# An unused tensor of 32 bytes ahead of the shared SBUF region of a two-block transformer kernel

## The chip, the cores and the metric

The kernel runs on one core of a Trainium2 chip. The metric is the device time of one execution in microseconds; the kernel before has a median of 802.84 us over three runs.

## What is computed

256 rows of a width of 1024 go through two transformer blocks, all in float32. The reference, cut to its frame:

```python
def first_block(x, c, ...):
    mod = silu(c) @ w_ada + b_ada                    # 1024 x 6144
    sh1, sc1, g1, sh2, sc2, g2 = split(mod, 6)
    h = rmsnorm(x, gain0) * (1 + sc1) + sh1
    y = token_mixer(h, w_in, w_out, sinks, bias_hb)  # 8 causal heads, 8 heads with a window of 128,
    x = x + g1 * rmsnorm(y, gain1)                   # and a bias by distance for each head
    h = rmsnorm(x, gain2) * (1 + sc2) + sh2
    y = square(relu(h @ w1 + b1)) @ w2 + b2          # hidden width 4096
    return x + g2 * rmsnorm(y, gain3)

def second_block(x, ...):
    h = x + mixer_block(rms_norm(x), ...)            # four branches of width 256: conv, gated mixing,
    return h + swiglu(rms_norm(h), ...)              # stick-breaking and forgetting attention; hidden 2816
```

## The kernel before, in words

Every engine has its program written out by hand, and semaphores join them. The weights stream through in units of 128 x 1024 floats (512 KB). SP loads unit after unit into a ring of slots in the tensor `raw`; ACT rounds a unit to the matmul's format into `wh` (L591), DVE writes the remainder `raw - wh` into `wl` (L955), and PE multiplies three times for each product: high by high, low by high, high by low. Where the weights are the stationary operand and 256 columns of the activations move, the three are L1335 to L1337; where activations are stationary and 512 columns of the weights move, they are L1343 to L1345. The activations are held transposed and split in the same way, in `xT`, in `hid` (the hidden layer of a feed-forward part) and in `yT` (the outputs of the four branches).

In the first 130 us or so there are two more slots for incoming units, `raw_more`, and 40 units of `w_ada` are mixed into the stream: DVE multiplies these with `cT` and adds them up in `ada_sum` (L1033); eight later units of `w_ada` go through `rows_tmp` into `G2` (L1141). After the units `w_in` 5 and 17 SP also issues eight loads each of `dbias`, the bias by distance of the 16 heads: each load fills 16 partitions with 8 heads x 1024 bytes, from a table in HBM in which the source steps back one element from partition to partition:

```python
for g in range(P // COPIES):
    sp.dma_start(dbias[COPIES * g:COPIES * (g + 1), heads, :],
                 bass.AP(tensor=bias_dram.tensor, offset=P - 1 - COPIES * g + N_MOBA * half * COPIES * DIST,
                         ap=[[DIST - 1, COPIES], [COPIES * DIST, N_MOBA], [1, ROWS]]))\
        .then_inc(bias_loaded[half], 16)
```

SP's queue is worked in order, so a weight unit that is issued behind such a burst comes behind it. (DIST is 384, ROWS 256, COPIES 16.)

Attention in the first block: PE multiplies qT and kT into a bank (L1476, L1481), DVE adds dbias (L1070, L1072), ACT takes the exponentials, PE transposes the probabilities and multiplies them by `vall` (L1507, L1508). In the second block `score` uses the same lines for fT, cumq and cumk. L963 and L964 split a transposed result into `xT` or `yT`.

SBUF is laid out in the order of allocation, each tensor rounded up to a multiple of 32 bytes in each partition. After the tensors that live through the whole kernel comes one region that three sets share in turn, each starting at the same byte:

```python
with ExitStack() as s1:
    hid = sb("hid", [P, D_FF // P, 2 * ROWS], f32r, s1)
with ExitStack() as s2:
    qT = sb("qT", [P, 8, ROWS], f32, s2)
```

The second set goes on with kT, vall, dbias, ada_sum and raw_more; the third is yT, sig, gu, vn, yb, svq, fkv, fsq, sbT, cbc, xcp (2 x 258 floats), fT, cumq and cumk. In the built program the region starts at byte 152544.

Of the kernel before, what the change touches and what calls it, by code (L numbers as in the profile page):

```python
# [26 lines left out]
P = 128  # L27
# [150 lines left out]
def build_program(nc, a):  # L178
# [25 lines left out]
    with ctx:  # L204
        def sb(name, shape, dt=f32, scope=ctx):
            return scope.enter_context(nc.sbuf_tensor(name, shape, dt))
# [65 lines left out]
        fx_ms = sb("fx_ms", [P, RT, 8])  # L272
        fx_rstd = sb("fx_rstd", [P, RT, 8])
        gqs = sb("gqs", [P, 1])

        with ExitStack() as s1:
            hid = sb("hid", [P, D_FF // P, 2 * ROWS], f32r, s1)
# [1495 lines left out]
```

## Time and profile before

| | |
|---|---|
| runs | 801.65, 802.84, 805.12 us; median 802.84 us |
| profiled execution | span 807.2 us from first to last instruction, mean granted clock 0.972; its time around the span isn't given |
| busy | PE 93%, weight loads 80%, DVE 62%, ACT 54%, POOL 5% of the span |
| DMA | 150.50 MB, mean 186 GB/s |
| chain that ended last | PE 77%, DVE 8%, DMA 8%, ACT 4% |

The span is that of one execution under the profiler; the runs are timed without it. A share of busy time says how much of the span an engine had an instruction in hand. The chain is followed back from the last instruction to what released it at each step.

### The profile page before, as it was taken

How to read it: one execution, taken by the hardware profiler on the slowest of the kernel's cores; microseconds unless marked ns; L12 is line 12 of the kernel's file. 1: busy time of each engine (PE TensorE's matmuls, PEld its weight loads, DVE VectorE, ACT ScalarE, POOL GpSimd, SP SyncE). 2: the span in 40 equal slices, each digit the busy share in tenths (PEclk: the TensorE clock that was granted, in tenths of full speed). 3: DMA queues.
4: the chain of work that ended last, by engine and by line, in shares of the span. 5: the costliest groups of instructions: out<-in, count | busy, mean ns of one | idle time of the engine just before them, and what ended most of it. 6: DMA issues, size and time to landing. Idle time of an engine off the chain costs nothing.

```text
span 807.2 us, 12596 instructions
## 1 busy us (share of the span) xinstructions
PE 751.0 (93%) x4414; PEld 643.8 (80%) x4414; DVE 504.2 (62%) x720; ACT 437.7 (54%) x680; POOL 44.3 (5%) x77
## 2 busy tenths in 40 slices
PE   0499989969999999997999999999897999999998
PEld 0498856659999887775989777777687999999886
DVE  6868488577778744348747564755656666556443
ACT  0644567666666433345654677654546666665331
POOL 3100100010000100005102000000000000000000
PEclk9899979979999999999999999999997999999999
DMA  8999966317777655443665554534444666665551
GB/s 313 342 294 349 264 228 196 104 56 233 225 216 258 228 189 183 149 138 104 204 190 156 164 175 117 175 126 136 154 127 131 182 184 181 180 183 191 199 182 53
DMA packets 137166, 150.50 MB, mean 186 GB/s; under 512 B 6163, under 2 KB 111782, under 8 KB 137128
## 3 DMA queue, kind: packets, MB, share of 16 engines
q1 hardware_dynamic: 135278, 145.28, 59.2%
q10 hardware_dynamic: 1852, 4.75, 1.6%
q8 instruction: 22, 0.36, 0.2%
q14 instruction: 14, 0.11, 0.0%
HBM read 148.57 MB, written 1.44 MB: 186 GB/s over the span
## 4 chain that ended last, share of the span: by engine, by line
PE 77%; DVE 8%; DMA 8%; ACT 4%; issue 3%; POOL 0%; SPq 0%; POOLq 0%; DVEq 0%; ACTq 0%
PE acc L1343 13%; PE acc L1345 12%; PE acc L1344 12%; PE acc L1335 10%; PE acc L1336 10%; PE acc L1337 10%; DMA raw<-in_w_in 4%; DMA raw<-in_w_ada 3%; DVE wl L955 2%; PE aux L1324 2%; PE aux L1507 1%; ACT wh L591 1%; DMA raw<-in_w_out 1%; DVE ada_sum L1033 1%; PE aux L1481 1%
## 5 line engine op out<-in xcount | busy, mean ns | idle before, releaser
L955 DVE TENSOR_TENSOR wl<-raw,wh 128x1024 fp32r<-128x1024 f32 x217 | 266.4, 1233 | 185.7 <-ACT wh L591 184.8
L591 ACT ACTIVATE wh<-raw 128x1024 fp32r<-128x1024 f32 x217 | 228.2, 1057 | 144.5 <-PE acc L1345 114.5
L1335 PE MATMUL acc<-xT,wh 128*128 128x256 f32 x792 | 227.8, 288 | 6.3 <-DVE xT L985 4.1
L1336 PE MATMUL acc<-xT,wh 128*128 128x256 f32 x792 | 226.9, 286 | 0.0
L1337 PE MATMUL acc<-xT,wl 128*128 128x256 f32 x792 | 226.8, 286 | 0.0
L1335 PEld LDWEIGHTS acc<-xT,wh 128*128 128x128 f32 x792 | 155.0, 196 | 8.7 <-issue 7.1
L1336 PEld LDWEIGHTS acc<-xT,wh 128*128 128x128 f32 x792 | 155.0, 196 | 0.1
L1337 PEld LDWEIGHTS acc<-xT,wl 128*128 128x128 f32 x792 | 154.9, 196 | 0.0
L1343 PE MATMUL acc<-wh,xT 128*128 128x512 f32 (+1 forms) x272 | 110.6, 407 | 4.5 <-DVE xT L977 2.4
L1345 PE MATMUL acc<-wh,xT 128*128 128x512 f32 (+1 forms) x272 | 105.8, 389 | 0.0
L1344 PE MATMUL acc<-wl,xT 128*128 128x512 f32 (+1 forms) x272 | 105.8, 389 | 0.0
L1343 PE MATMUL acc<-wh,hid 128*128 128x512 f32 x216 | 86.1, 399 | 0.0
L1345 PE MATMUL acc<-wh,hid 128*128 128x512 f32 x216 | 85.6, 396 | 0.0
L1344 PE MATMUL acc<-wl,hid 128*128 128x512 f32 x216 | 85.6, 396 | 0.0
L1343 PEld LDWEIGHTS acc<-wh,xT 128*128 128x128 f32 x272 | 52.0, 191 | 21.9 <-issue 9.2
L1345 PEld LDWEIGHTS acc<-wh,xT 128*128 128x128 f32 x272 | 52.0, 191 | 11.0
L1344 PEld LDWEIGHTS acc<-wl,xT 128*128 128x128 f32 x272 | 52.1, 192 | 9.0 <-issue 0.2
L1343 PEld LDWEIGHTS acc<-wh,hid 128*128 128x128 f32 x216 | 40.7, 188 | 12.6 <-issue 3.0
L1345 PEld LDWEIGHTS acc<-wh,hid 128*128 128x128 f32 x216 | 40.7, 188 | 9.9
L1344 PEld LDWEIGHTS acc<-wl,hid 128*128 128x128 f32 x216 | 40.7, 188 | 9.6
L1033 DVE SCALAR_TENSOR_TENSOR ada_sum<-raw,cT,ada_sum 128x1024 f32<-128x1024 f32 x27 | 34.6, 1283 | 6.3 <-DMA raw<-in_w_ada 5.5
L1324 PE MATMUL aux<-ident,rows_tmp 128*128 128x128 f32 x80 | 14.8, 350 | 18.7 <-DVE rows_tmp L968 12.4
(254 smaller groups left out, 729.5 us busy)
## 6 DMA issues: line engine op xcount, KB each, us to landing
raw<-in_w_in SPq DMA_DIRECT2D x66, 512.0 KB, 3.7
raw<-in_w SPq DMA_DIRECT2D x64, 512.0 KB, 4.1
raw<-in_w_ffn_in SPq DMA_DIRECT2D x44, 512.0 KB, 3.9
raw<-in_w_ada SPq DMA_DIRECT2D x27, 512.0 KB, 7.1
raw<-in_w_ffn_out SPq DMA_DIRECT2D x22, 512.0 KB, 3.2
raw_more<-in_w_ada SPq DMA_DIRECT2D x13, 512.0 KB, 8.7
raw<-in_w_out SPq DMA_DIRECT2D x13, 512.0 KB, 4.3
rows_tmp<-in_w_ada ACTq DMA_DIRECT2D x8, 512.0 KB
```

Of the source, the lines that this page charges most:

```text
L591: A(wh[:, s, :], raw_unit, ACT.Copy).then_inc(rounded, 1)
L955: V.tensor_tensor(wl[:, s, :], raw_slot(r), wh[:, s, :].bitcast(f32), ALU.subtract).then_inc(split_ready, 1)
L1033: V.scalar_tensor_tensor(out=sums, in0=raw_slot(place % FIRST_RING), scalar=cT[:, kt:kt + 1], in1=sums, op0=ALU.mult, op1=ALU.add).then_in ...
L1324: return mm(out, in_, ident[0:n, 0:n], start=True, stop=True, is_transpose=True)
L1335: mm(bank[:, 0:ROWS], wh[:, s, w], hi, start=(kt == 0), stop=False)
L1336: mm(bank[:, 0:ROWS], wh[:, s, w], lo, start=False, stop=False)
L1337: ins = mm(bank[:, 0:ROWS], wl[:, s, w], hi, start=False, stop=(kt == KT - 1))
L1343: mm(bank, hi, wh[:, s, cols], start=first, stop=False)
L1344: mm(bank, hi, wl[:, s, cols], start=False, stop=False)
L1345: return mm(bank, lo, wh[:, s, cols], start=False, stop=last)
L1481: last = mm(bank[:, 128:384], q[:, P:ROWS], k, start=True, stop=not more)
L1507: mm(bank[o:o + HD, 0:ROWS], v[:, 0, :], probsT[:, b, 0:ROWS], start=True, stop=False)
```

## The change

It allocates one tensor of 8 floats (32 bytes) in each partition behind `gqs`, the last of the lasting tensors. Nothing reads or writes it. The shared region starts at byte 152576 in the changed program. No instruction is added, removed or moved to another place in its engine's order.

```diff
@@ -272,6 +272,7 @@
         fx_ms = sb("fx_ms", [P, RT, 8])
         fx_rstd = sb("fx_rstd", [P, RT, 8])
         gqs = sb("gqs", [P, 1])
+        hid_align = sb("hid_align", [P, 8])
 
         with ExitStack() as s1:
             hid = sb("hid", [P, D_FF // P, 2 * ROWS], f32r, s1)
```

## Rows read from the trace of the kernel before

**Rows 1.** The page's head and part 1, TensorE: busy us, share, instructions.
```profile
span 807.2 us, 12596 instructions
...
PE 751.0 (93%) x4414; PEld 643.8 (80%) x4414; DVE 504.2 (62%) x720; ACT 437.7 (54%) x680; POOL 44.3 (5%) x77
```

**Rows 2.** The page, part 4: the chain that ended last, by engine.
```profile
PE 77%; DVE 8%; DMA 8%; ACT 4%; issue 3%; POOL 0%; SPq 0%; POOLq 0%; DVEq 0%; ACTq 0%
```

**Rows 3.** Groups by line and shape: busy us, mean ns; idle before, releaser.
```profile
L1345 PE MATMUL acc<-wh,xT 128*128 128x512 f32 x256 | 101.4, 396 | 0.0
...
L1345 PE MATMUL acc<-wh,hid 128*128 128x512 f32 x216 | 85.6, 396 | 0.0
```

**Rows 4.** Tiles raw and raw_more, 0 to 155 us: ns min/median/max, starts.
```profile
L1033 DVE SCALAR_TENSOR_TENSOR ada_sum<-raw,cT,ada_sum x27: 1277/1283/1286, 5.4 to 131.5; 128x1024 f32<-128x1024 f32 x27
L591 ACT ACTIVATE wh<-raw x19: 1047/1060/1065, 39.9 to 153.8; 128x1024 fp32r<-128x1024 f32 x19
...
L1033 DVE SCALAR_TENSOR_TENSOR ada_sum<-raw_more,cT,ada_sum x13: 1276/1283/2818, 12.6 to 127.3; 128x1024 f32<-128x1024 f32 x13
L591 ACT ACTIVATE wh<-raw_more x9: 1046/1059/1062, 32.8 to 150.6; 128x1024 fp32r<-128x1024 f32 x9
```

**Rows 5.** L1141 in the groups by shape; L963 by tile, ns min/median/max.
```profile
L1141 DVE SCALAR_TENSOR_TENSOR G<-rows_tmp,cT,G 128x1024 f32<-128x1024 f32 x8 | 10.2, 1278 | 0.0
...
L963 DVE CAST xT<-aux x8: 417/424/426, 106.7 to 155.7; 128x256 fp32r<-128x256 f32 x8
L963 DVE CAST yT<-aux x6: 415/425/425, 452.2 to 568.3; 128x256 fp32r<-128x256 f32 x6
```

**Rows 6.** Tiles kT and fT: the same matmul, ns min/median/max.
```profile
L1481 PE MATMUL aux<-kT,qT x32: 376/378/632, 74.0 to 147.4; 64*128 64x256 f32 x32
...
L1481 PE MATMUL aux<-fT x8: 374/376/378, 516.8 to 551.2; 64*128 64x256 f32 x8
```

**Rows 7.** Windows: us, PE, PEld, DVE, ACT, POOL busy, clock, DMA share, GB/s.
```profile
36.00:48.00 12.00, 10.46 (x70) 10.20 (x71) 9.78 (x14) 8.09 (x13) 0.00 (x0) 0.76 1.15 223
48.00:78.00 30.00, 29.61 (x202) 27.04 (x201) 22.11 (x20) 12.37 (x17) 0.00 (x0) 1.00 1.07 355
78.00:90.00 12.00, 10.63 (x80) 9.46 (x79) 6.62 (x15) 8.02 (x18) 0.00 (x0) 1.00 1.14 231
```

**Rows 8.** DMA, 60 to 78 us: mean rate; issues, KB, median us to landing.
```profile
DMA packets 5723, 6.33 MB, mean 352 GB/s; under 512 B 193, under 2 KB 4482, under 8 KB 5722
...
raw<-in_w_in SPq DMA_DIRECT2D x4, 512.0 KB, 6.8
raw<-in_w_ada SPq DMA_DIRECT2D x4, 512.0 KB, 7.0
raw_more<-in_w_ada SPq DMA_DIRECT2D x2, 512.0 KB, 6.6
raw_more<-in_w_in SPq DMA_DIRECT2D x2, 512.0 KB, 6.7
```

**Rows 9.** Windows around two falls of the clock, columns as in rows 7.
```profile
34.00:37.00 3.00, 0.00 (x0) 0.00 (x0) 2.77 (x6) 1.93 (x4) 0.00 (x0) 0.66 1.13 290
...
103.00:106.00 3.00, 3.00 (x11) 1.76 (x9) 2.97 (x8) 1.55 (x6) 0.00 (x0) 0.54 0.60 175
106.00:110.00 4.00, 3.33 (x11) 1.93 (x11) 3.97 (x10) 3.33 (x10) 0.00 (x0) 0.50 0.90 282
110.00:114.00 4.00, 4.00 (x13) 2.56 (x12) 3.44 (x8) 2.50 (x8) 0.00 (x0) 0.56 0.93 342
```

**Rows 10.** Chain that ended last, in order of time: start us, us, what.
```profile
44.49 10.89 DMA raw<-in_w_in
...
57.75 5.45 DMA raw<-in_w_in
...
65.57 7.00 DMA raw<-in_w_in
...
74.99 6.84 DMA raw<-in_w_in
...
89.57 7.87 DMA raw<-in_w_out
```

## The prediction

> **What bounds the kernel now.** I read the page's parts 1 and 4 first. TensorE is busy 93% of the span [rows 1], and the chain that ended last runs over PE for 77%, DVE and DMA for 8% each, ACT for 4% [rows 2]. So a change counts if it alters the time of a matmul, or, ahead of 90 us, the time of a transfer: there the chain goes from one weight load to the next, with pieces of 5 to 11 us that are each the wait for one raw<-in_w_in or raw<-in_w_out [rows 10]. In that stage the DMA engines' share is above 1 and PE still loses time in two places, 36 to 48 us and 78 to 90 us, where the rate falls from 355 to 223 and 231 GB/s [rows 7]. These are the two bursts of eight dbias loads.
>
> **What the change does.** It issues nothing: no instruction reads or writes hid_align, and the order of instructions on each engine is the same before and after. What moves are addresses. In the built programs, hid, qT and yT begin at byte 152544 of each partition before, which is 32 past a multiple of 64, and at 152576 after, a multiple of 64 (and of 1024). Everything sized in multiples of 64 behind them moves with them from 32 past to 0 past: kT, vall, dbias, ada_sum, raw_more; sig, gu, vn, yb, svq, fkv, fsq, sbT, cbc, xcp. The exception is what lies behind xcp: one row of it is 2 x 258 x 4 = 2064 bytes, laid out as 2080, so fT, cumq and cumk start at a multiple of 64 before and 32 past one after. raw, wh, wl, x_rows, xT, act_t, val_t and G lie at multiples of 64 in both. So the trace of before already holds both placements side by side, and each term is a comparison of two of its rows.
>
> **TensorE.** 648 matmuls take hid as an operand (three groups of 216) and 96 take yT. The same instruction, with the same 128x512 moving tile, takes 396 ns in the mean with xT as its other operand, 0 past 64, and 396 ns with hid, 32 past [rows 3]. I take 0; the rounding of the two means leaves 648 x 0.5 ns = 0.3 us either way. For the operands that lose their placement: L1481 takes 376 ns with fT (aligned now) and 378 ns with kT and qT (not aligned now) [rows 6]; if that 2 ns were the placement, the eight fT matmuls of L1481 would cost 0.02 us, and four times as much for the 32 matmuls on fT, cumq and cumk. Taken as 0.
>
> **ACT and DVE.** Reading raw_more against raw: L591 has a median of 1059 against 1060 ns, L1033 1283 against 1283 ns [rows 4]. (One L1033 on raw_more took 2818 ns; twelve of its thirteen did not, so the placement isn't its cause.) L1033 also reads and writes ada_sum, which moves in all 40 of its calls: the nearest row with all operands aligned is L1141, the same operation on G, with 1278 ns [rows 5]. 40 x 5 ns = 0.2 us at most, most of it beside transfers. Writing: L963 casts 128x256 into xT (aligned) in 424 ns and into yT (not aligned) in 425 ns [rows 5]; 0.
>
> **DMA into raw_more.** 22 weight units go through it (13 ada units and 9 others, by the counts of L1033 and L591 [rows 4]). Between 60 and 78 us, where the stream runs at 352 GB/s, the aligned and the unaligned slots receive the same two tensors: w_in lands after 6.8 us in raw and 6.7 us in raw_more, w_ada after 7.0 and 6.6 us [rows 8]. The unaligned slots are no later. Twelve such issues in 18 us are one every 1.5 us, so about 4.6 are under way at once, and the largest difference, 0.4 us, is 0.4 / 4.6 = 0.09 us of each one's own; over 22 units that bounds the term at 1.9 us either way. I take 0, because the sign of the difference is against a gain.
>
> **DMA into dbias.** This is the one kind of access to the region that has no aligned twin in the trace: 16 loads of 128 KB, each into 16 partitions, in rows of 1024 bytes, from source addresses that step by 383 elements. They are slow: 223 and 231 GB/s in their two 12 us windows against 355 between them [rows 7]. At 355 GB/s the same bytes would take 12 x 223 / 355 = 7.5 us and 12 x 231 / 355 = 7.8 us, so what makes them slow is worth up to 4.5 + 4.2 = 8.7 us of the queue. On the chain it is less: the wait that holds the first burst is 10.89 us and the one behind the second 7.87 us, against 5.45, 7.00 and 6.84 us (mean 6.43) for the three between [rows 10]; 4.46 + 1.44 = 5.9 us. That is the ceiling of what the placement could give back. From below, a cost of the new placement can't be excluded by a row (no transfer of this trace lands at a multiple of 1024); I bound it by the same 5.9 us again. I take 0: the start 32 past 64 is shared with raw_more, which pays nothing, while the few partitions, the short rows and the odd source addresses are dbias's own and stay.
>
> A rule of the Trainium skill speaks against my zero. The page "DMA: Bandwidth & Descriptors", section "How a descriptor splits into AXI transactions", says that a transfer piece starting off a 256-byte boundary begins with a transaction from the boundary below and so costs extra beats of 32 bytes. The old region starts 224 past such a boundary and the new one at 0, so by that page a dbias row would go from 39 beats to 32, and my estimate from it is 18% of the two 12 us windows, 4.3 us, or 798.5 us. By the same rule a 512-byte piece of w_in would take 23 beats in raw_more and 20 in raw; the 6.7 against 6.8 us of [rows 8] does not show that, and the page speaks of bytes fetched, which may mean the source alone.
>
> **The sum.** 0 (PE) + 0 (ACT, DVE) + 0 (raw_more) + 0 (dbias) against the profiled execution's span of 807.2 us. No time of that execution around the span is given; its span alone is 4.4 us above the median of the three runs, 802.84 us, which spread from 801.65 to 805.12. I carry the zero to the median: **802.8 us**.
>
> **The rivals.**
> - *Placement is what slows dbias.* For: the two bursts are the slow places of a DMA-bound stage, and their targets all start 32 past 64. Against: raw_more. Taking back all of it gives 802.8 - 5.9 = 796.9 us; half gives 799.9 us.
> - *Slower: dbias rows at the new start write more slowly.* All sixteen heads' rows would start at a multiple of 1024, which no transfer here does. Price: the excess on the chain once more, + 5.9 us, 808.7 us. It decides from a slowing by about two thirds of that, 4 us. Against it: raw, wh and xT lie 128 past a multiple of 512 and hid 480 past, and nothing in [rows 3, 4, 8] tells them apart.
> - *The clock.* The granted clock falls to 1.2 GHz (0.50) after PE has stood idle, as it had from 34 to 37 us, and between 103 and 114 us it is 0.54, 0.50 and 0.56 [rows 9]. That second stretch is (0.46 x 3 + 0.50 x 4 + 0.44 x 4) x 2 = 10.3 us at half clock with PE nearly always busy, so 5.1 us lost. If small shifts of the transfers removed that stretch, or added one like it, the time would be 797.7 or 807.9 us. Neither is favoured.
> - *It doesn't do what it says* for fT, cumq and cumk; priced above at under 0.1 us, so it joins the forecast.
>
> **How the numbers follow.** A measurement of this kernel can tell about 0.5%, 4 us, from no change. No change: 0.80, with its own range 800.5 to 806, the spread of the three runs and a microsecond more. Placement slows dbias: 0.11, from 795 to 801, of which I count 0.09 as faster by over 0.5% and 0.02 as within. Slower dbias: 0.04. The clock: 0.05, half to each side. So faster by over 0.5%: 0.09 + 0.025, rounded to 0.12; slower: 0.04 + 0.025, with rounding 0.06; within: 0.82. The range reaches down to 799, which takes in half of the dbias gain and the 1.9 us of raw_more, and up to 806.5.
>
> **What would show it.** Right: the mean ns of L1335 to L1345, L591, L955 and L1033 as before within 1 or 2 ns; the windows 36:48 and 78:90 still near 225 GB/s; the chain still with a piece near 11 us for the first raw<-in_w_in behind dbias; L1481 on fT at 376 to 378 ns. The dbias rival: over 300 GB/s in those windows, that piece near 6.5 us, all that follows earlier by 4 to 6 us. The slower one: under 200 GB/s there. The clock: one stretch more or fewer at 0.50. My forecast is wrong if the median leaves 799 to 806.5, and my reasons are if any group that touches the region changes by over 1%.

## The result, and the profile after

The changed kernel takes 797.14 us (median of six runs, 796.65 to 799.90); the kernel before has a median of 805.62 us over six runs, the three of the table ahead and three new ones (806.11, 806.54 and 807.47 us). The ratio on record is 0.9907, with a 95% interval of 0.9883 to 0.9931, which is 7.5 us; the two medians by themselves differ by 8.5 us. Two more measurements of the same kernel, below, gave 0.9907 again. The forecast was no change, 799.0 to 806.5 us. It was wrong: the change gains, and the time lies 1.9 us below the range.

The profiled execution of the changed kernel took 799.9 us, with a span of 798.2 us; before it was 807.2 us [rows 1]. Both are slow members of their group: 799.9 is the longest of the six runs, and a span of 807.2 us with the same 1.7 us around it would be 808.9 us (an estimate), longer than any of the six runs before. All lines behind line 275 of the code have moved down by one. The page's head, part 1 and part 4, against [rows 1, 2]:

```profile
span 798.2 us, 12596 instructions
...
PE 743.2 (93%) x4414; PEld 639.1 (80%) x4414; DVE 503.7 (63%) x720; ACT 437.4 (55%) x680; POOL 44.0 (6%) x77
...
PE 82%; DVE 8%; ACT 3%; DMA 3%; issue 3%; POOL 0%; SPq 0%; POOLq 0%; DVEq 0%; ACTq 0%
```

DMA's share of the chain fell from 8% to 3%, PE's rose from 77% to 82%. PE's busy time is 7.8 us less, with the same 4414 matmuls. The three windows of [rows 7], and after them the windows that correspond to [rows 9]; the columns are us, PE, PEld, DVE, ACT and POOL busy, granted clock, DMA share, GB/s:

```profile
36.00:48.00 12.00, 9.54 (x61) 9.27 (x62) 9.61 (x14) 8.93 (x15) 0.00 (x0) 0.70 1.13 253
48.00:78.00 30.00, 29.62 (x201) 27.05 (x200) 22.73 (x19) 13.52 (x19) 0.00 (x0) 1.00 1.07 377
78.00:90.00 12.00, 12.00 (x93) 11.04 (x92) 9.40 (x21) 8.09 (x19) 0.00 (x0) 1.00 0.98 201
...
96.00:99.00 3.00, 3.00 (x29) 3.00 (x29) 3.00 (x2) 2.59 (x8) 1.23 (x1) 1.00 0.42 167
99.00:110.00 11.00, 10.54 (x59) 7.33 (x59) 10.91 (x25) 8.03 (x24) 0.00 (x0) 1.00 0.84 279
```

In these two executions the stream of weights runs at 377 GB/s where it ran at 355 (two more executions of the change, below, give 360 and 367), and PE has no gap left from 78 to 90 us. (The 201 GB/s there is a queue with less in it, at a DMA share of 0.98 for 1.14.) The clock stays at 2.4 GHz between 99 and 110 us, where before it was at half from 103 to 113 us. The same stretch before, at the same point of the work, shows PE idle for over half of the 3 us ahead of the fall:

```profile
100.00:103.00 3.00, 1.33 (x13) 1.21 (x12) 3.00 (x2) 2.61 (x8) 1.26 (x1) 1.00 0.13 52
103.00:114.00 11.00, 10.33 (x32) 6.25 (x30) 10.38 (x24) 7.37 (x22) 0.00 (x0) 0.53 0.83 274
```

The chain of the changed kernel, in order of time, no longer goes over DMA between 43 and 78 us as in [rows 10]. It stays on PE, and meets the queue again at the second burst, where the wait is 6.34 us in place of 7.87:

```profile
42.64 0.58 PE acc L1336
...
75.49 0.60 ACT vall L715
76.14 0.39 PE acc L1336
...
87.09 6.34 DMA raw<-in_w_out
...
99.71 0.40 DVE logits L1073
...
155.56 1.16 ACT val_t L609 x2
```

The same pieces of the chain before:

```profile
103.75 0.40 DVE logits L1072
...
162.33 1.16 ACT val_t L608 x2
```

So the gain between the two profiled executions comes in three parts. By the logits piece, the changed kernel is 103.75 - 99.71 = 4.0 us ahead; I put this down to the transfers, on which the chain lies up to there. By the val_t piece it is 162.33 - 155.56 = 6.8 us ahead, so 2.7 us come from the stretch that was at half clock. The two spans differ by 9.0 us, so 2.2 us come later, and 1.2 of these are matmuls on hid, which the groups by line and shape show, before and after:

```profile
L1343 PE MATMUL acc<-wh,hid 128*128 128x512 f32 x216 | 86.1, 399 | 0.0
...
L1344 PE MATMUL acc<-wl,hid 128*128 128x512 f32 x216 | 85.6, 396 | 0.0
```

```profile
L1344 PE MATMUL acc<-wh,hid 128*128 128x512 f32 x216 | 85.7, 397 | 0.0
L1346 PE MATMUL acc<-wh,hid 128*128 128x512 f32 x216 | 85.2, 395 | 0.0
L1345 PE MATMUL acc<-wl,hid 128*128 128x512 f32 x216 | 85.2, 394 | 0.0
```

The three groups sum to 257.3 us before (the third stands in [rows 3]) and 256.1 us after. What ACT and DVE take is unchanged: L955 and L591 have means of 1233 and 1056 ns after, 1233 and 1057 before. The last 1.0 us was not traced to a line; kernels whose matmuls on hid cost the same differ by up to 1.9 us there (table at the end of the experiments).

### The profile page after: what moved, and what is told of

Read it like the earlier page. It is cut to its first block, busy times and chain, and to the rows that moved or that the text cites. A ratio compares the mean times of both kernels' runs of the same rounds, so it can differ in the third digit from the quotient of the medians.

```text
span 798.2 us, 12596 instructions
## 1 busy us (share of the span) xinstructions
PE 743.2 (93%) x4414; PEld 639.1 (80%) x4414; DVE 503.7 (63%) x720; ACT 437.4 (55%) x680; POOL 44.0 (6%) x77
## 4 chain that ended last, share of the span: by engine, by line
PE 82%; DVE 8%; ACT 3%; DMA 3%; issue 3%; POOL 0%; SPq 0%; POOLq 0%; DVEq 0%; ACTq 0%
PE acc L1344 13%; PE acc L1346 13%; PE acc L1345 13%; PE acc L1336 12%; PE acc L1337 12%; PE acc L1338 12%; DMA raw<-in_w_ada 2%; DVE ada_sum L1034 2%; PE aux L1325 2%; DVE wl L956 2%; PE aux L1508 1%; PE aux L1482 1%; DMA raw<-in_w_out 1%; PE aux L1477 1%; ACT wh L592 1%
## 5 line engine op out<-in xcount | busy, mean ns | idle before, releaser
L956 DVE TENSOR_TENSOR wl<-raw,wh 128x1024 fp32r<-128x1024 f32 x217 | 266.4, 1233 | 186.6 <-ACT wh L592 185.9
L592 ACT ACTIVATE wh<-raw 128x1024 fp32r<-128x1024 f32 x217 | 228.0, 1056 | 133.8 <-PE acc L1346 112.8
```

The lines of the kernel that those rows point to most:

```text
L592: A(wh[:, s, :], raw_unit, ACT.Copy).then_inc(rounded, 1)
L956: V.tensor_tensor(wl[:, s, :], raw_slot(r), wh[:, s, :].bitcast(f32), ALU.subtract).then_inc(split_ready, 1)
```

## The experiments

"Start" is the distance of a tensor's first byte above a multiple of 256 bytes; before, it is 128 for raw (and for wh, wl, x and xT behind it) and 224 for the region. Ratios are against the kernel before, run beside each on the same chip, with 95% intervals.

| kernel | raw's start | region's start | median us | ratio |
|---|---|---|---|---|
| the change | 128 | 0 | 797.14 | 0.9907 (0.9883 to 0.9931) |
| pad 64 | 128 | 32 | 804.83 | 1.0002 (0.9988 to 1.0017) |
| pad 96 | 128 | 64 | 803.11 | 0.9973 (0.9958 to 0.9987) |
| second set alone | 128 | 0; hid, third set 224 | 799.42 | 0.9935 (0.9918 to 0.9951) |
| hid, third set alone | 128 | 0; second set 224 | 804.41 | 0.9998 (0.9982 to 1.0013) |
| the change again | 128 | 0 | 798.04 | 0.9907 (0.9886 to 0.9927) |
| dbias alone | 128 | 224; dbias 0 | 803.54 | 0.9975 (0.9958 to 0.9991) |
| raw_more alone | 128 | 224; raw_more 0 | 802.01 | 0.9951 (0.9930 to 0.9972) |
| raw at 512 | 0 | 96 | 800.56 | 0.9928 (0.9904 to 0.9952) |
| both at 512 | 0 | 0 | 795.05 | 0.9868 (0.9844 to 0.9892) |
| raw off 32, region at 0 | 160 | 0 | 799.50 | 0.9933 (0.9909 to 0.9958) |
| raw at 256 | 0 | 96 | 800.43 | 0.9938 (0.9914 to 0.9961) |
| second set again | 128 | 0; hid, third set 224 | 799.57 | 0.9925 (0.9908 to 0.9942) |
| the change, third time | 128 | 0 | 797.86 | 0.9907 (0.9889 to 0.9926) |
| both at 256 | 0 | 0 | 794.50 | 0.9865 (0.9844 to 0.9887) |

**Which distance counts.** The first two vary the pad:

```diff
-        hid_align = sb("hid_align", [P, 8])
+        hid_align = sb("hid_align", [P, 16])
```

> The pad is 64 bytes, so the region moves but stays 32 past a multiple of 64 (and 32 past a multiple of 256, where it was 224). Theory A, transfers into SBUF are slower when a row starts 32 past a multiple of 64: no gain, 803 to 806 us, like the kernel before. Theory B, what counts is the distance above a multiple of 256 (a start just above one wastes little): part or most of the gain, 797 to 800. Theory D, any shift of the layout gives another time by chance of the clock and the queue: anything from 797 to 807.

Measured: 1.0002. Moving the region does nothing by itself that the runs can tell, which speaks against chance (theory D), and a small distance above a multiple of 256 wastes as much as a large one (B in its first form falls). With [P, 24]:

> The pad is 96 bytes, so the region starts at a multiple of 64 but 64 past a multiple of 256. Theory A (64 bytes count): the whole gain, 796 to 799 us. Theory B (the multiple of 256 or 1024 counts): less than the change gave, 799 to 803. Theory D (chance): anything from 797 to 807.

Measured: 0.9973, 2.2 us (1.0 to 3.4). A multiple of 64 that is no multiple of 256 gives 2 us, where the change gives 7.5, so theory A falls as the cause of most of it. Even these 2 us aren't shown to be transfers: in this kernel's profile the three matmul groups on hid sum to 254.2 us, 3.1 us less than before, for a reason that the last section gives.

**Which tensors.** A tensor of [P, 8] ahead of qT in the second set alone, and then one ahead of hid and one ahead of yT:

```diff
         with ExitStack() as s2:
+            pad2 = sb("pad2", [P, 8], f32, s2)
             qT = sb("qT", [P, 8, ROWS], f32, s2)
```

> Only the second set (qT, kT, vall, dbias, ada_sum, raw_more) moves to a multiple of 64; hid and the third set stay 32 past one, fT, cumq and cumk stay at a multiple. Theory A (transfers into raw_more and dbias): the whole gain, 796 to 799 us, with the chain's wait behind the first dbias burst near 8.5 us in place of 10.9. Theory C (matmuls and other instructions on hid and yT): no gain, 803 to 806.

> The complement: hid and the third set start at a multiple of 64, the second set stays 32 past one. Theory A (transfers into raw_more and dbias): no gain, 803 to 806 us. Theory C (matmuls on hid and yT): the whole gain, 797 to 799. If both this kernel and its complement gain part of it, both theories hold in part.

Measured: 0.9935 and 0.9998. The second set carries most of the gain; hid and the third set alone carry none that the runs can tell (the interval leaves room for 1.4 us), though the three matmul groups of hid sum to 256.1 us in that kernel's profile, as after the change. Then one tensor at a time, dbias with pads of 8 floats ahead of it and 56 behind, raw_more with 8 ahead:

```diff
+            pad2 = sb("pad2", [P, 8], f32, s2)
             dbias = sb("dbias", [P, N_HEADS, ROWS], f32, s2)
+            pad2b = sb("pad2b", [P, 56], f32, s2)
             ada_sum = sb("ada_sum", [P, 5 * D], f32, s2)
```

> dbias alone is moved to a multiple of 1024; raw_more, ada_sum and all else stay 224 past a multiple of 256, as before. If the short rows of dbias are what the placement slows: most of the gain, 799 to 801 us, and the first weight behind the first burst 2 us or so sooner on the chain. If it is the weight transfers into raw_more: no gain, 803 to 806.

> raw_more alone is moved to a multiple of 1024. If the weight transfers carry the gain: 799 to 801 us, with a higher rate than 355 GB/s between 48 and 78 us. If dbias carries it: 803 to 806.

Measured: 0.9975 and 0.9951. Both carry a part, 2.0 and 3.9 us of the 805.6 us, and the sum, 5.9, agrees with the 5.2 to 6.0 us of the second set. The windows of 30 us between the bursts, with dbias alone moved and then with raw_more alone moved, show the difference in kind: the stream is faster only with raw_more. (With no target at a multiple of 256, single executions give 341 to 356 GB/s there: 355 before, 356 with pad 64, 350 with pad 96, 341 with hid and the third set alone. So 348 is one of these, and 366 is outside them.)

```profile
48.00:78.00 30.00, 29.46 (x200) 26.89 (x199) 22.01 (x19) 12.20 (x17) 0.00 (x0) 1.00 1.06 348
```

```profile
48.00:78.00 30.00, 29.61 (x202) 27.05 (x201) 23.04 (x20) 13.31 (x18) 0.00 (x0) 1.00 1.06 366
```

The change itself, beside these:

> The changed kernel once more, beside the next three. If the gain is a property of the placement it comes back, 796 to 799 us and a ratio near 0.991; if it was a chance of one set of runs, it comes out nearer to 1, and at the 799.4 us of the kernel in which the second set alone was moved.

Measured: 0.9907. It came back.

**Is raw itself off its place?** 96, 8 and 32 floats ahead of raw in three kernels, none ahead of the region:

```diff
+        ring_align = sb("ring_align", [P, 96])
         raw = sb("raw", [P, RING, UNIT])
```

> 96 floats of padding go ahead of raw, so that raw, which takes most of the weights and lay 128 past a multiple of 256 (and of 512), starts at a multiple of 512; the region stays 32 past a multiple of 64, at 96 past one of 256. If only the distance from a multiple of 64 counts: no gain, 803 to 806 us. If what counts is whether a 512-byte row crosses a boundary of 256 or 512 bytes, raw's own transfers in the first 100 us, three times as many as raw_more's, get faster: a gain as large as the change's or larger, 792 to 799.

> 32 floats of padding ahead of raw: raw starts at a multiple of 256 that is no multiple of 512, and the region lies 96 past a multiple of 256, the same as in the run with raw at a multiple of 512. If the boundary that counts is 256 bytes: the same gain as there, near 800.5 us. If it is 512 bytes: no gain, 803 to 806 us, since each 512-byte row of w_in still crosses one.

Measured: 0.9928 and 0.9938. raw was slow at a start of 128, although that is a multiple of 64, and a multiple of 256 serves as well as one of 512. It is worth 5 to 6 us with the region no better placed than before (96 past a multiple of 256 for 224), and the matmul groups on hid sum to 257.3 us in both kernels, as before, so none of it is theirs.

> 8 floats of padding go ahead of raw in place of the region: the region starts at a multiple of 1024 as in the change, but raw, wh, wl, x, xT and all lasting tensors are now 32 past a multiple of 64 (160 past one of 256). If a start 32 past 64 slows transfers by itself: slower than the change by what raw's share of the stream makes, 800 to 806 us. If only crossing a boundary of 256 or 512 counts: raw crossed it before as well, so like the change, 796 to 799. If any engine's reads were slower off 64, the matmuls on xT and the rounding would show it in their mean ns.

Measured: 0.9933, between the two expectations; its interval ends just short of the change's 0.9907 and overlaps that one's, and its median, 799.5 us, is 1.5 to 2.4 us above the three medians of the change. raw 32 past a multiple of 64 is little or no worse than 128 past one of 256. Its matmuls on hid cost what they cost before, 1.2 us more than in the change, although hid lies at a multiple of 1024 here; more of that in the last section.

**The transfers by themselves.** A kernel that computes nothing: it leaves out both blocks and stores x unchanged.

```diff
+PLACES = [("at_zero", 0), ("at_thirtytwo", 32), ("at_sixtyfour", 64), ("at_onetwentyeight", 128),
+          ("at_twotwentyfour", 224), ("at_twofiftysix", 256)]
...
+            for name, _ in PLACES:
+                stage(name, "columns")
```

> No computation: it loads x and stores it, and between that loads w1 and w2 many times into tensors that start 0, 32, 64, 128, 224 and 256 bytes past a multiple of 1024, 18 units of 512 KB for each through a ring of 6, first in rows of 512 bytes, then of 4096, then bursts of dbias's shape (16 partitions, rows of 1024 bytes, odd sources) at 0, 32, 64 and 224. If the distance from a multiple of 64 counts: 0, 64, 128 and 256 are alike and faster than 32 and 224. If crossing 256 counts: 0 and 256 are alike and faster than the rest. If crossing 512 counts: 0 alone is faster for the rows of 512. By my forecast all would be alike to 2%. With 4096-byte rows I expect differences an eighth as large, under 2%.

Its windows, each inside one stage. First, rows of 512 bytes at 0, 32, 64, 128, 224 and 256 past a multiple of 1024:

```profile
10.00:30.00 20.00, 0.00 (x0) 1.00 1.15 347
40.00:65.00 25.00, 0.00 (x0) 1.00 1.16 290
75.00:100.00 25.00, 0.00 (x0) 1.00 1.17 290
110.00:135.00 25.00, 0.00 (x0) 1.00 1.20 291
145.00:170.00 25.00, 0.00 (x0) 1.00 1.21 290
180.00:200.00 20.00, 0.00 (x0) 1.00 1.15 346
```

Two values, and nothing between: 347 GB/s at a multiple of 256, 290 at any other start. Each row of 512 bytes then crosses two boundaries of 256 bytes in place of one, and it doesn't matter by how much. The issues say the same over all the loads of this kernel, median us to landing in the last column:

```profile
at_zero<-in_w SPq DMA_DIRECT2D x54, 512.0 KB, 6.1
at_thirtytwo<-in_w SPq DMA_DIRECT2D x54, 512.0 KB, 7.4
at_sixtyfour<-in_w SPq DMA_DIRECT2D x54, 512.0 KB, 7.4
at_onetwentyeight<-in_w SPq DMA_DIRECT2D x54, 512.0 KB, 7.4
at_twotwentyfour<-in_w SPq DMA_DIRECT2D x54, 512.0 KB, 7.4
at_twofiftysix<-in_w SPq DMA_DIRECT2D x54, 512.0 KB, 6.1
```

The rows of 4096 bytes, at 0, 32, 224 and 256, differ by up to 5%, more than the 2% that I expected, and not in the order of the rows of 512: a start of 256 is no faster than one of 32. This part ran once, so whether the start matters for long rows isn't shown:

```profile
208.00:226.00 18.00, 0.00 (x0) 1.00 1.02 415
233.00:252.00 19.00, 0.00 (x0) 1.00 1.02 405
...
312.00:332.00 20.00, 0.00 (x0) 1.00 0.99 394
339.00:357.00 18.00, 0.00 (x0) 1.00 1.00 403
```

Bursts of dbias's shape, 2.1 MB each, at 0, 32, 64 and 224:

```profile
361.90:380.00 18.10, 0.00 (x0) 1.00 0.78 116
380.10:400.70 20.60, 0.00 (x0) 1.00 0.85 102
400.80:419.60 18.80, 0.00 (x0) 1.00 0.81 112
419.70:439.70 20.00, 0.00 (x0) 1.00 0.85 105
```

Here a multiple of 64 helps by itself: 112 GB/s at 64 against 102 and 105 at 32 and 224, and 116 at 0. The kernel repeats these bursts later in reverse order, with the same ranking: 20.6, 19.3, 20.3 and 17.9 us for starts of 224, 64, 32 and 0, against 20.1, 18.9, 20.7 and 18.1 us here. The burst is slow at every place. Going from 224 to 0 saves 2 to 3 us of 20, and the kernel has 16 loads of this shape: that fits the 2.0 us of the run with dbias alone. Going to 64 saves 1.2 us, which may be a part of what the pad of 96 bytes gained.

The same way, a unit of 512 KB in rows of 512 bytes takes 1.81 us at 290 GB/s and 1.51 us at 347. By the order of the stream in the code, five of the units that go through raw_more and nine of those that go through raw, up to the second burst, have such rows. My estimate from these figures is 1.5 us and 2.7 us of the queue. The runs gave 3.9 and 5 to 6 us. What is above the estimate wasn't taken apart; the clock, below, is the likeliest part of it.

**The two together.** Pads of 96 and 40 floats, and of 32 and 40:

```diff
+        ring_align = sb("ring_align", [P, 32])
         raw = sb("raw", [P, RING, UNIT])
...
+        hid_align = sb("hid_align", [P, 40])
```

> raw and the region both start at a multiple of 512 (96 floats of padding ahead of raw, 40 ahead of the region). Theory A2, a transfer's row costs more where it crosses a boundary of 256 or 512 bytes: both gains together, a ratio near 0.985, 792 to 796 us. If the two gains are one and the same (the queue gives back only so much before something else in the first 100 us ends last): no better than the change, 796 to 800.

> raw and the region both at a multiple of 256 bytes; raw is at no multiple of 512 (32 floats of padding ahead of raw, 40 ahead of the region). If the boundary that counts is 256 bytes, for full kernels as for bare transfers: like the kernel with both at 512, 794 to 797 us, ratio near 0.987. If 512 counts too: 798 to 801.

Measured: 0.9868 and 0.9865. Both are faster than the change, 794.5 us for the better one, and 512 has nothing over 256. But the two gains of the transfers don't add up. Of the 10.9 us, 4.6 are matmuls: the three groups on hid sum to 252.7 us, against 257.3. That leaves 6.3 us, as much as the change has without its 1.2 us of matmuls. So what these kernels have over the change, 3.4 us, is the 3.4 us of matmuls, and for the transfers the second expectation of the first of them held: with the region in place, raw in place as well gives nothing that the runs can tell. Between 48 and 78 us the weights come in at 366 and 378 GB/s, and in the three executions of the change at 377, 360 and 367.

```profile
L1345 PE MATMUL acc<-wh,hid 128*128 128x512 f32 x216 | 84.6, 392 | 0.0
L1346 PE MATMUL acc<-wl,hid 128*128 128x512 f32 x216 | 84.1, 389 | 0.0
L1347 PE MATMUL acc<-wh,hid 128*128 128x512 f32 x216 | 84.0, 389 | 0.0
```

**Is the second set all of it?** It and the change, side by side:

> The second set alone at a multiple of 1024, once more, this time beside the whole change on the same chip. If the transfers into raw_more and dbias are all of the gain: equal to the change within the intervals, both near 0.992. If hid and the third set carry 2 us more: a ratio about 0.003 above the change's.

> The changed kernel a third time, as the partner of the run before it: 796 to 799 us, ratio 0.990 to 0.993.

Measured: 799.57 us (798.82 to 800.62) and 797.86 us (797.32 to 798.48), ratios 0.9925 and 0.9907. The intervals overlap, but no run of the one is as fast as the slowest of the other, and the 1.7 us between the medians is near the 1.2 us by which the matmul groups on hid differ. So the second set is most of it, and the matmuls on hid are the likely rest.

The profiles say the same by stage. The first column is the distance from the start of wh up to that of hid, above a multiple of 256 bytes; the second is when the first matmul on hid starts, in us; the third is the time from there to the start of the last one. Each figure is of one execution.

| kernels | wh to hid | first matmul on hid | from there to the last |
|---|---|---|---|
| before | 96 | 268.4 | 534.8 |
| dbias alone | 96 | 263.3 | 534.7 |
| pad 64 | 160 | 266.8 | 532.5 |
| pad 96 | 192 | 265.9 | 531.3 |
| hid, third set alone | 128 | 264.0 | 531.7 |
| raw_more alone | 96 | 263.1 | 533.1 |
| second set alone, twice | 96 | 261.8, 260.7 | 533.0, 533.0 |
| raw at 512, at 256 | 96 | 261.8, 259.4 | 533.0, 534.5 |
| raw off 32, region at 0 | 96 | 260.4 | 532.9 |
| the change, three times | 128 | 262.2, 260.3, 259.7 | 532.0, 531.8, 531.9 |
| both at 512, at 256 | 0 | 260.2, 259.6 | 529.3, 529.0 |

The second column is the transfers with the clock, the third nearly all the matmuls.

## Why the prediction was wrong

- **"Everything moves from 32 past to 0 past 64 ... the trace of before already holds both placements side by side."** This is the step that failed. I took a multiple of 64 for the boundary that matters, and no row said so. raw lies at a multiple of 64, but 128 past one of 256, and the bare transfers show 128 to be exactly as slow as 224. So 6.8 against 6.7 us of [rows 8] compared two slow places, and the agreement meant nothing.
- **DMA into raw_more: 0, bounded by 1.9 us.** Measured: 3.9 us (2.3 to 5.6) with raw_more alone, and this is the term with the largest error. The bound failed with the comparison behind it. Issue-to-landing times of transfers that share a queue were a weak measure besides: each includes its neighbours' time.
- **DMA into dbias: 0, ceiling 5.9 us.** Measured: 2.0 us (0.7 to 3.4), inside the ceiling. Where the trace has no twin I should have given the gain more than a chance of 0.11. That the bursts' excess is mostly of their shape was right: the burst is slow at every start. That the dbias rival's price, 796.9 us, is near the measured time is luck, for dbias carries about a quarter of the gain.
- **The rule against my zero.** The Trainium skill, "DMA: Bandwidth & Descriptors", "How a descriptor splits into AXI transactions", named the right boundary, and it holds for destinations in SBUF: 347 against 290 GB/s. Its beats are not what is paid: by its rule I work out, as an estimate, 16, 17, 18, 20 and 23 beats for a 512-byte row at starts of 0, 32, 64, 128 and 224, and the trace gives one price to the last four. I took the absence of a difference between 20 and 23 beats as evidence against the rule as a whole; it was evidence only about these two starts. My estimate from it, 798.5 us, came near the measured time with the whole gain in the dbias rows; that too is luck.
- **TensorE: 0, within 0.3 us.** Measured: 1.2 us in the groups with the change, and 4.6 us with raw and the region both in place. The two equal means of 396 ns in [rows 3] were of different mixtures: the group on xT has half-clock matmuls in it (up to 628 ns), the group on hid none (at most 400 ns). The medians in a stretch at full clock differ, and they stood in the trace of before. There, for hid from 275 to 360 us and xT from 470 to 570 us (ns min/median/max):

```profile
L1345 PE MATMUL acc<-wh,hid x111: 390/397/400, 275.2 to 359.6; 128*128 128x512 f32 x111
```

```profile
L1345 PE MATMUL acc<-wh,xT x94: 387/389/397, 472.0 to 569.5; 128*128 128x512 f32 x94
```

- **The clock, "5.1 us ... neither is favoured".** The stretch at half clock did go, with 2.7 us of gain in place of 5.1. And it looks like no rival by itself but like a consequence of the transfers: all five kernels in which raw and raw_more both start off a multiple of 256 have such a stretch, and all eleven other profiles, the three of the change among them, have none (a granted clock of 1.00 from 80 to 120 us). Its length varies: from 80 to 120 us the granted clock averages 0.87 before, 0.91 with pad 64, and 0.96 with pad 96, with dbias alone and with hid and the third set alone, where the fall comes earlier, at 88 us. No run changed the clock by itself. Why 2.7 and not 5.1 was not tried; DVE is busy for 10.91 of the 11.00 us of that stretch after the change, so it may be DVE that holds it back there. I priced the two apart and gave neither the sum, 4.0 + 2.7 us, which is most of the 9.0 us between the two profiles.
- **The sum.** I carried the zero to 802.84 us, a median of three runs. With three more it is 805.62 us, and beside the later kernels it was 804.89 to 806.32 us. The low base put the range low, so that the time missed it by 1.9 us only, with a gain of 7.5.
- **Right:** ACT and DVE aren't touched (means of L955, L591, L1033 within 2 ns); fT, cumq and cumk, which lose their placement, cost nothing (L1482 on fT has a median of 376 ns after as L1481 had before); the ceiling on dbias.

## What to carry to other kernels

Put what a DMA fills at a multiple of 256 bytes in its partition wherever rows are short (rows of 512 bytes lose 16% of the rate otherwise). For matmuls with 512 moving columns, try the two operands at the same distance above a multiple of 256 bytes: the traces point that way, though no run was made to test it. Look up the addresses of the tensors that serve as the aligned reference before concluding that alignment doesn't matter. Compare instructions of two groups by medians in a stretch of one clock, never by means over the whole span. And where a queue feeds PE with little to spare, add to a transfer's gain what the clock gives back once PE's gap is gone.

## What the runs showed that I had not expected

Matmuls with activations as the stationary operand and 512 columns of weights moving depend on where both operands lie. By the start of wh and of hid above a multiple of 256, the group of 216 on wl (396 ns before) has a mean of 396 ns at 128 and 224, 394 at 128 and 0, 397 at 128 and 32, 392 at 128 and 64, 389 at 0 and 0, 396 at 160 and 0, and 396 at 0 and 96. Neither the distance of hid alone nor that of wh alone orders these, but the difference of the two does. At a difference of 96 stand three quite different placements, 128 and 224, 0 and 96, 160 and 0, and they agree to the nanosecond (before, raw at 512, and raw off 32; ns min/median/max):

```profile
L1344 PE MATMUL acc<-wl,hid x216: 392/397/400, 268.6 to 803.4; 128*128 128x512 f32 x108
```

```profile
L1345 PE MATMUL acc<-wl,hid x216: 392/397/400, 262.0 to 795.0; 128*128 128x512 f32 x108
```

```profile
L1345 PE MATMUL acc<-wl,hid x216: 392/397/400, 260.7 to 793.6; 128*128 128x512 f32 x108
```

By the difference from wh up to hid, the three groups sum to 252.7 us at 0, 254.2 at 192, 256.1 at 128, 256.5 at 160 and 257.3 at 96. Pad 96, the one at 192:

```profile
L1345 PE MATMUL acc<-wl,hid 128*128 128x512 f32 x216 | 84.7, 392 | 0.0
```

The matmuls on xT fit as well. By the sizes in the code xT always lies at the same distance as wh, a difference of 0, and they have a median of 389 to 391 ns at full clock before, after, with raw off 32 and with both at 256, like hid's 389 with both at 256. The rule was read from kernels built for another question, and no run was made to test it; why a difference costs what it costs is open.
